# Router logits computed token-major, the choice chain regrouped, three row transfers and several waits moved

## The diff under test

- Logits: the token columns of `hT` become the stationary operand and the router's 16 columns the moving one, so that the logits of a tile come out token-major in `bank[4]`. The copy to `lgq` and the product with `fold` are gone.
- Choice: the first max and match_replace read the transposed affinities in PSUM, without the copy to `affT`. The scan's result is no longer multiplied by `selT` before the transpose; `selT` is transposed on its own, ahead of `cumT`, and the two are multiplied after. `select` does the two `is_equal` first and signals them, then the two products with the affinities.
- Rows: three of the four row transfers move from behind expert 1 to behind the last norm of the first block; the waits on them move or shrink.
- Group 0: the product `conv(1)` of group 0 moves ahead of the compression products; the waits on `st_sb` and `kc_sb` move from in front of the group loop into the group, behind its first projections.
- Start: `vecs` gets a semaphore of its own, and TensorE waits for the identity alone.

The other hunks only follow these (a name, and ScalarE and the load of slot 7 waiting on the new counts).

```diff
@@ -518,7 +517,7 @@
                     if s == 9:
                         sp.wait_ge(poolY_ps, PAIRS)
                     if s == 7:
-                        sp.wait_ge(route_ps, 2)
+                        sp.wait_ge(route_ps, 1)
                     r.load(s, strip_of(s, e, n))
 
             def paired(e, slots):
@@ -675,7 +674,7 @@
         def _(act):
             chain = Chain(act, act_chain)
             act.dma_start(consts[:, 0:P], a["consts"][:, 0:P]).then_inc(in_ident, 16)
-            act.dma_start(vecs[:, :], a["vecs"]).then_inc(in_ident, 16)
+            act.dma_start(vecs[:, :], a["vecs"]).then_inc(in_vecs, 16)
             act.dma_start(consts[:, P:NCONST], a["consts"][:, P:NCONST]).then_inc(in_tables, 16)
 
 
@@ -783,9 +782,7 @@
             expert(0)
             expert(1)
 
-            for c, n in enumerate(("norm_ple_post", "g_post_mix_2", "g_post_ffn_2")):
-                act.dma_start(grows[:, c, :], a[n][0].partition_broadcast(P)).then_inc(in_rows, 16)
-            act.dma_start(hgrow, a["ml_head_g_2"][0].partition_broadcast(P)).then_inc(in_rows, 16)
+            act.dma_start(grows[:, 0, :], a["norm_ple_post"][0].partition_broadcast(P)).then_inc(in_rows, 16)
             act.wait_ge(pT_ps, 1)
             act.activation(pT.rearrange("p k t -> p (k t)"), bank[6], ACT.Copy).then_inc(pT_sb, 1)
             for b in range(4):
@@ -828,6 +825,9 @@
                 for h in range(2):
                     act.wait_ge(x3_done, 2 * t + h + 1)
                     half_squares(4, x, t, h)
+            act.dma_start(hgrow, a["ml_head_g_2"][0].partition_broadcast(P)).then_inc(in_rows, 16)
+            for c, n in enumerate(("g_post_mix_2", "g_post_ffn_2")):
+                act.dma_start(grows[:, 1 + c, :], a[n][0].partition_broadcast(P)).then_inc(in_rows, 16)
 
 
             act.wait_ge(ga_ps, 1)
@@ -1009,9 +1009,9 @@
                 for _ in range(n):
                     mm(o[:, 0:a.shape[1]], a[:, 0:P], a)
 
-            pe.wait_ge(idle_in, 1)
+            pe.wait_ge(dve_chain, 1)
             idle(6, sA[:, 0, 0, :])
-            pe.wait_ge(in_ident, 32)
+            pe.wait_ge(in_ident, 16)
             for t in range(NT):
                 pe.wait_ge((in_x, in_x1)[t], 16)
                 tile_turn(x, 0, t)
@@ -1126,11 +1126,10 @@
 
             def logits(t):
                 for k in range(KC):
-                    c = k % 4
-                    if c == 0:
+                    if k % 4 == 0:
                         pe.wait_ge(hT_done, 5 + 2 * t + k // 4)
-                    ins = mm(bank[5][32 * c:32 * c + 32, t * P:(t + 1) * P], wr[:, k, :], hT[:, k, t * P:(t + 1) * P],
-                             k < 4, k >= 4)
+                    ins = mm(bank[4][:, t * EXPERTS:(t + 1) * EXPERTS], hT[:, k, t * P:(t + 1) * P], wr[:, k, 0:EXPERTS],
+                             k == 0, k == KC - 1)
                 return ins
 
             out_tile(1, 1, 0, KC // 2).then_inc(free[4], 1)
@@ -1144,19 +1143,17 @@
             pe.wait_ge(x1_done, 4)
             half_turn(x, 0, 1, 1)
             logits(1).then_inc(route_ps, 1)
-            pe.wait_ge(route_sb, 1)
-            for t in range(NT):
-                ins = mm(bank[4][:, t * 16:t * 16 + 16], lgq[:, t * P:(t + 1) * P], const("fold"))
-            ins.then_inc(route_ps, 1)
             idle(5, ident)
-            pe.wait_ge(route_sb, 3)
+            pe.wait_ge(route_sb, 2)
             for t in range(NT):
                 ins = pe.transpose(bank[5][0:EXPERTS, t * P:(t + 1) * P], lgE[:, t, :], ident)
             ins.then_inc(route_ps, 1)
             idle(22, ident)
-            pe.wait_ge(route_sb, 4)
-            for t in range(NT):
-                ins = pe.transpose(bank[6][:, t * 16:t * 16 + 16], cumT[:, t * P:(t + 1) * P], ident[0:EXPERTS, 0:EXPERTS])
+            for n, row in enumerate((selT, cumT)):
+                pe.wait_ge(route_sb, 3 + n)
+                for t in range(NT):
+                    ins = pe.transpose(bank[6][:, (2 * n + t) * EXPERTS:(2 * n + t + 1) * EXPERTS], row[:, t * P:(t + 1) * P],
+                                       ident[0:EXPERTS, 0:EXPERTS])
             ins.then_inc(route_ps, 1)
 
 
@@ -1178,6 +1175,8 @@
                         ins = mm(bank[3][32 * c:32 * c + 32, 0:256], sel[:, t, 0, :], xn[:, t, c * 256:(c + 1) * 256],
                                  t == 0, t == NT - 1)
                 ins.then_inc(xe_ps, 1)
+                if sel is not sele:
+                    pe.wait_ge(sel_done, 2)
                 for t in range(NT):
                     for c in range(4):
                         ins = mm(bank[2][32 * c:32 * c + 32, t * P:(t + 1) * P], sel[:, t, 1, :], ident)
@@ -1405,9 +1404,18 @@
                         for u in range(NT):
                             ins = mm(bank[4][:, T + u * 56:T + u * 56 + 56], gaT[:, u * P:(u + 1) * P], const("both"))
                         ins.then_inc(ga_ps, 1)
+            def conv(m, ks=range(KC)):
+
+                for k in ks:
+                    ins = mm(bank[7 - m][:, T:2 * T], tstrip[0][:, k, m * P:(m + 1) * P], hT[:, k, :], k == 0, k == KC - 1)
+                return ins
+
+            r.arrived(2, 1)
+            r.arrived(0, 1)
+            pe.wait_ge(kvc_sb, 1)
+            conv(1)
             pe.wait_ge(pe_sb, 1)
             pe.wait_ge(kvc_sb, 2)
-            r.arrived(2, 1)
             w1 = tslot[2].rearrange("p (l h) -> p l h", l=CMP_L)
             for l in range(CMP_L):
                 for m in range(2):
@@ -1418,16 +1426,7 @@
                         ins.then_inc(tfree[5], 1)
             ins.then_inc(cmp_ps, 1)
 
-            def conv(m, ks=range(KC)):
-
-                for k in ks:
-                    ins = mm(bank[7 - m][:, T:2 * T], tstrip[0][:, k, m * P:(m + 1) * P], hT[:, k, :], k == 0, k == KC - 1)
-                return ins
-
-            r.arrived(0, 1)
-            for m in range(2):
-                ins = conv(m)
-            ins.then_inc(proj_ps, 1)
+            conv(0).then_inc(proj_ps, 1)
 
             pe.wait_ge(em_sb, 1)
             for n, row in enumerate((aR, emR)):
@@ -1444,8 +1443,6 @@
                 for i in range(4):
                     ins = mm(bank[3][32 * i:32 * i + 32, g * HD:(g + 1) * HD], hidv[:, g, :], w2[:, HD:2 * HD])
             ins.then_inc(cmp_ps, 1)
-            pe.wait_ge(st_sb, 2)
-            pe.wait_ge(kc_sb, 2)
 
 
             def scores(g, hp):
@@ -1505,6 +1502,7 @@
 
                 pe.wait_ge(proj_sb, g * 7 + 1)
                 pe.nop(nofuse=True)
+                pe.wait_ge(st_sb, 1)
                 mm(bank[7][:, T:2 * T], const("ones", 4), negMd[:, bass.ds(g * T, T)]).then_inc(d_ps, 1)
 
                 for t in range(NT):
@@ -1515,6 +1513,8 @@
                 pe.wait_ge(proj_sb, g * 7 + 3)
                 pe.wait_ge(kx_swap, g * 32 + 32)
                 pe.nop(nofuse=True)
+                pe.wait_ge(st_sb, 2)
+                pe.wait_ge(kc_sb, 2)
                 scores(g, 0)
                 pe.wait_ge(d_in, g + 1)
                 r.arrived(1, 1)
@@ -1800,8 +1800,8 @@
                 for t in range(NT):
                     tile_gained(c, b0, t)
 
-            dve.memset(sA[:, 0, 0, :], 1.0).then_inc(idle_in, 1)
-            dve.wait_ge(in_ident, 32)
+            chain(dve.memset(sA[:, 0, 0, :], 1.0))
+            dve.wait_ge(in_vecs, 16)
             gained(0, 0)
 
             def qk_normed(j):
@@ -1859,8 +1859,6 @@
                                       bank[2 * t + h], ALU.add).then_inc(x1_done, 1)
                 tile_gained(2, 0, t)
             dve.wait_ge(route_ps, 1)
-            dve.tensor_copy(lgq, bank[5][:, 0:T]).then_inc(route_sb, 1)
-            dve.wait_ge(route_ps, 2)
             chain(dve.tensor_reduce(nmE, bank[4][:, 0:32].rearrange("p (t e) -> p t e", t=NT), AX, ALU.max, negate=True))
             dve.wait_ge(rs_done, 6)
             dve.tensor_tensor(nmE, nmE, rst[:, 4:6], ALU.mult).then_inc(route_sb, 1)
@@ -1868,26 +1866,31 @@
             dve.wait_ge(lg_exp, 1)
             chain(dve.reciprocal(smE, smE))
             dve.tensor_tensor(lgE, lgE, smE.unsqueeze(2).broadcast_to([P, NT, EXPERTS]), ALU.mult).then_inc(route_sb, 1)
+            dve.wait_ge(route_ps, 2)
+            for it in range(CAP // 8):
+
+                aff = affT if it else bank[5][0:EXPERTS, 0:T]
+                chain(dve.max(m8, aff))
+                chain(dve.match_replace(affT, m8, aff, -1.0))
+            dve.tensor_scalar(selT, affT, 0.0, None, ALU.is_lt).then_inc(route_sb, 1)
+            dve.wait_ge(route_sb, 3)
+            dve.tensor_tensor_scan(cumT, onesT, selT, 0.0, ALU.mult, ALU.add).then_inc(route_sb, 1)
             dve.wait_ge(route_ps, 3)
-            chain(dve.tensor_copy(affT, bank[5][0:EXPERTS, 0:T]))
-            for it in range(CAP // 8):
-
-                chain(dve.max(m8, affT))
-                chain(dve.match_replace(affT, m8, affT, -1.0))
-            chain(dve.tensor_scalar(selT, affT, 0.0, None, ALU.is_lt))
```

(24 more changed lines are left out.)

## The computation

```python
def expert_choice_ffn(h, w_router, w_gate, w_up, w_down):
    cap = EC_CAPACITY * S // N_EXPERTS                    # 32
    aff = jax.nn.softmax(jnp.einsum('bsd,de->bse', h, w_router).astype(jnp.float32), axis=-1)
    gates, idx = lax.top_k(aff.transpose(0, 2, 1), cap)
    xe = h[bidx, idx]
    a = jnp.einsum('becd,edf->becf', xe, w_gate)
    b = jnp.einsum('becd,edf->becf', xe, w_up)
    ye = jnp.einsum('becf,efd->becd', jax.nn.silu(a) * b, w_down)
    return jnp.zeros_like(h).at[bidx, idx].add(ye * gates[..., None].astype(h.dtype))
```

## Baseline

| what | value |
|---|---|
| median of 3 runs | 1666.66 us |
| the profiled execution's own time | 1666.4 us |
| its span | 1664.6 us |
| busy over the span | PE 1346.3 us (81%), DVE 512.6, ACT 188.5, POOL 39.2 |
| 88 to 111 us (end of attention, out projection) | PE busy 23.0 of 23.0 us, DMA share 0.39 |
| 119.37 to 133.3 us (choice chain, gather, first slot of expert 0) | PE busy 11.76 of 13.93 us (44 + 18 filler products among it), DMA share 0.68 |
| 166 to 1030 us (experts) | PE busy 572.5 of 864 us, DMA share 1.00, 431 GB/s |
| 1030 to 1070 us | PE busy 35.1 of 40 us, DMA share 0.93 |
| 1070 to 1110 us (start of block two) | PE busy 38.3 of 40 us, DMA share 0.23 |
| 1110 to 1664 us | PE busy 544.3 of 554 us, DMA share 0.36 |
| idle of PE ahead of the experts' products | 248.8 us, ended by the landing of `in_experts` |
| landing of the four rows after their issue at 212.9 to 214.7 us | 15.7, 26.4, 37.0 and 46.9 us |

### One profiled run, no edit

How to read it: one execution, slowest core, us unless ns; L and a number is a source line. 1 busy time by engine, 2 the same in 40 slices (tenths; PEclk the granted TensorE clock), 3 DMA queues, 4 the chain that set the end, 5 groups by cost and what they waited for, 6 DMA issues and landing times. The chain is left out here.

```text
span 1664.6 us, 21143 instructions
## 1 busy us (share of the span) xinstructions
PE 1346.3 (81%) x8808; PEld 777.4 (47%) x8808; DVE 512.6 (31%) x1055; ACT 188.5 (11%) x496; POOL 39.2 (2%) x104
## 2 busy tenths in 40 slices
PE   9998566666667656765666679999999999999997
PEld 5553121121113111311122123688888999599953
DVE  3432011011101101100110110445555664467875
ACT  2320010000000000000000000214443000100000
POOL 1100000000000000000000000000000000000000
PEclk9999797788779878988888899999999999999999
DMA  9668999999999999999999999613342442444332
GB/s 401 267 252 363 430 428 434 428 431 430 434 426 434 429 430 436 430 429 430 433 430 428 433 430 427 289 67 115 117 167 87 177 179 75 195 153 152 126 142 85
DMA packets 30621, 517.98 MB, mean 311 GB/s; under 512 B 3425, under 2 KB 4449, under 8 KB 7137
## 3 DMA queue, kind: packets, MB, share of 16 engines
q1 hardware_dynamic: 28640, 514.01, 73.9%
q10 hardware_dynamic: 1920, 3.10, 0.5%
HBM read 515.53 MB, written 1.05 MB: 310 GB/s over the span
## 5 line engine op out<-in xcount | busy, mean ns | idle before, releaser
L982 PE MATMUL ps<-ring,scr 128*32 128x512 f32 (+2 forms) x3130 | 472.6, 731 | 254.3 <-DMA ring<-in_experts 248.8
L982 PEld LDWEIGHTS ps<-ring,scr 128*32 128x32 f32 (+1 forms) x3130 | 121.9, 132 | 579.9 <-issue 296.0
L982 PE MATMUL ps<-turned_T,ring 128*128 128x128 f32 (+1 forms) x1760 | 245.2, 299 | 1.8 <-DVE scr L2057 1.0
L982 PEld LDWEIGHTS ps<-turned_T,ring 128*128 128x128 f32 x1760 | 227.4, 192 | 15.3 <-issue 5.5
L982 PE MATMUL ps<-scr 128*128 128x128 f32 (+10 forms) x876 | 163.4, 381 | 16.9 <-DVE scr L1916 12.2
L982 PEld LDWEIGHTS ps<-scr 128*128 128x128 f32 (+4 forms) x876 | 92.7, 178 | 82.4 <-issue 43.9
L982 PE MATMUL ps<-ring,turned_T 128*128 128x128 f32 (+3 forms) x512 | 128.9, 410 | 0.3 <-DMA ring<-in_w_in 0.2
L1909 DVE SCALAR_TENSOR_TENSOR scr<-scr,ps 128x512 f32<-128x512 f32 x16 | 11.0, 687 | 302.2 <-PE ps L982 302.2
L982 PEld LDWEIGHTS ps<-ring,turned_T 128*128 128x128 f32 x512 | 82.1, 191 | 44.3 <-issue 32.0
L1919 DVE TENSOR_TENSOR x<-x,ps 128x512 f32<-128x512 f32 x60 | 41.2, 687 | 194.9 <-PE ps L982 194.9
L1907 DVE SCALAR_TENSOR_TENSOR scr<-scr,ps 128x512 f32<-128x512 f32 x16 | 11.0, 687 | 224.5 <-ACT scr L770 224.5
(11 more groups left out here) (309 smaller groups left out, 1028.7 us busy)
## 6 DMA issues: line engine op xcount, KB each, us to landing
ring<-in_experts SPq DMA_DIRECT2D x69, 4096.0 KB, 23.3
ring<-in_experts SPq DMA_DIRECT2D x50, 2048.0 KB, 22.0
ring<-in_w_ffn_in SPq DMA_DIRECT2D x11, 2048.0 KB, 7.8
ring<-in_w_merge SPq DMA_DIRECT2D x10, 2048.0 KB, 7.8
ring<-in_w_ffn_down SPq DMA_DIRECT2D x11, 1024.0 KB, 4.8
ring<-in_w_out SPq DMA_DIRECT2D x4, 2048.0 KB, 25.6
ring<-in_w_ml SPq DMA_DIRECT2D x4, 2048.0 KB, 7.7
ring<-in_w_nsa SPq DMA_DIRECT2D x4, 2048.0 KB, 7.8
```

The source lines that it names most:

```text
L982: return pe.matmul(o, l, rr, start=start, stop=stop)
```

## Forecast, written ahead of the run

Stretches were costed by their own limits, the DMA engines in the expert stream and PE in group 0. Router 0.5, rows 3.3, group 0 1.6 and start 0.2 sum to 5.6 us, giving 1661.1 us, range 1657.5 to 1665.0.

## Timing with the edit

The kernel needs nearly the same time, 0.36% less.

| kernel | median | lowest to highest | runs |
|---|---|---|---|
| before | 1666.56 us | 1666.3 to 1672.29 | 8 |
| after | 1661.74 us | 1660.68 to 1663.39 | 8 |

The medians differ by 4.8 us or 0.3%. The ratio after to before is 0.9964, with a 95% interval of 0.9952 to 0.9976, so the kernel after is faster. Lone runs 5 to 6 us above their fellows, like the 1672.29, occur with kernels on either side; they are not left out of the ratios and widen the intervals, while the medians hardly feel them, so sizes are taken from medians here. The spread matters too: seven of the eight runs before lie within 0.4 us, while the eight after lie over 2.7 us, and the profiled one, 1663.39 us with a span of 1661.6, is the slowest of them.

A forecast was written before the change was run, and what follows sets the result against it.

The forecast's parts named there:

- the queue's share of the engines: Expert stream: queue q10's 1.84 MB took 3.1% of 150 us, 4.65 us; the three rows leaving, 1.31 MB, save 3.3 us.
- The rows are free where they go: The three moved row transfers go where the DMA share is 0.23, into a gap of ScalarE, and should cost nothing.
- The fear: Strongest way to slower: rows land 40 us or more after issue, GpSimd stages group 0 some 10 us late; near 1669 us.
- Group 0, two closed waits of TensorE for 1.6 us: Group 0: convolution product fills 0.73 us before the compression products, first projection no longer waits 0.98 us; 1.6 us gained.
- The start, where TensorE no longer waits for the vectors, 0.2 us: Start: transposes no longer wait for the vectors, but the first projection soon waits for its weights; 0.2 us gained.
- The router, 0.5 us faster: Router: the choice chain before expert 0 frees its first slot gets about 0.5 us shorter net, gained at the end.
- together this part loses 0.6 us: Router logits: dropping copy and fold saves 1.1 us, but 16 turned loads take 1.8 us instead of 0.65; 0.6 us lost.
- the forecast's own terms: Router: logits lose 0.6 us; dropped copy and product 0.4 us each against a 0.2 multiply; gather starts 0.4 us sooner.

## Looking back

### Why the prediction came out near, and which of its steps failed

The main cause of the outcome, 4.8 us less, is the three row transfers that left the expert stream. Where the 16 experts' weights stream at 431 GB/s with all DMA engines busy, TensorE waits for them, so each transfer less in the stretch is time. With these transfers moved and nothing else changed, the kernel went from 1666.56 to 1663.34 us, 3.2 us less. The forecast was 3.3 us, worked out from the queue's share of the engines. Most of the rest, 1.9 us, is two waits of TensorE that closed at the start of group 0.

- **The rows are free where they go: right in effect, by another reading.** The forecast put them where the DMA share is 0.23. They were issued at 1068.3 to 1069.6 us, when the share was still 1.01, in the last loads of the full stretch; the share fell to 0.59 by 1074 to 1076 us. The fear was that they would land 40 us or more after issue and hold up group 0. They landed 5.3 to 7.5 us after issue, by 1077 us, and GpSimd first reads one at 1103 us. In the middle of the full stream the same transfers took 26 to 47 us.
- **Group 0, two closed waits of TensorE for 1.6 us: right, a little small.** With only `conv(1)` and the waits of group 0 moved, the kernel took 1664.64 us, 1.9 less. The two waits that the forecast named add up to 1.71 us and not to 1.6, and each was worth slightly more from start to start: 0.80 us for 0.73, and 1.06 for 0.98.
- **The start, where TensorE no longer waits for the vectors, 0.2 us: nothing that shows.** In the trace after, the transposes start at 6.46 us, 6.36 before, and the first projection at 8.53, 8.45 before, because the warm-up products in front took 5.49 us instead of 4.24. In the trace of the whole change with wide logits products they took 4.39 us; there the transposes start at 5.41 us, and the first projection, at 8.33, has waited 1.01 us for its weights. So the weights end this wait, as was forecast, and some 0.1 us is left of the gain. The start was not run alone; rows, group 0 and the router with wide products sum to 5.53 us against 5.51 measured together, which leaves nothing for it.
- **The router, 0.5 us faster: this step failed.** With the router's part alone the kernel took 1666.81 us in the median, 0.25 more than before, with runs from 1665.85 to 1668.45; by medians that can't be told from before, but six of the ten runs are slower than the median before, and by up to 1.9 us. What failed was the price of turning the operands round, "together this part loses 0.6 us". It holds at full clock: with the logits left expert-major and the choice chain regrouped the kernel took 1665.59 us, and with token-major logits of 128 moving columns 1666.17. The whole part then gains 0.4 us, which is also what the forecast's own terms add up to (it said 0.5). But it priced every product at the speed of before. The new products have 16 columns to move behind each load of 128; while the second 16 of them ran the granted clock fell to half, and it stayed there for 6 us and more. Everything on TensorE in this stretch then ran slower, among it the 44 fillers, put there to bridge a wait: 4.99 us became 6.58, and the transposes that VectorE waited for stood behind them. In the traces of the router part alone the gather began at 130.8 us with 16 moving columns and at 128.5 us with 128, and the DMA stream, which waits for expert 0, began as much later (135.4 against 133.0 us). With the moving operand widened to 128 columns, and besides only the places of the results in PSUM changed, the clock stayed at 1.00 and the kernel took 1666.17 us in nearly every run.

The Trainium skill (TensorE: Matmul & The Clock Gate, Part 1) says that the slow clock is the default state and that activity releases it, and its table of states has two levels. The traces agree with the two levels: windows in which the clock doesn't change stand at 1.00 or at 0.50, and those of 0.81, 0.71 and 0.98 lie where it falls or rises. The same page, in its section LDWEIGHTS (loading the stationary operand), gives a load as its columns divided by 1.2 in ns; an estimate from that is 107 ns for 128 columns and 27 for 32. The traces agree within about a tenth: 1.86 us for 16 loads is 116 ns each, and 0.38 us for 16 is 24 ns.

The total came out at 1661.74 us against 1661.1 forecast, inside the range, because the failed step was small beside the two that held, and in part by luck: the run of the whole change whose trace shows the full loss took 1663.39 us, and had the clock fallen so in every run the miss would have been 2.3 us. Without the clock's loss the whole change was measured too: with wide logits it took 1661.06 us. Two of the eight runs with narrow ones, 1660.68 and 1660.89 us, were faster than that, which suggests that a narrow form that kept its clock would be slightly better still.

What stays open: why the clock falls fully in some runs, partly or not at all in others. Only profiled runs show the clock of a stretch, and both profiled runs with narrow logits, 1663.39 us for the whole change and 1668.45 for the router part alone, were the slowest of their kind. That in the faster runs the clock fell later, for a shorter time or never is inferred from their times and from the form with wide products, not read from a trace. Nor does a run show why products with 16 moving columns lower the clock while TensorE's records show it busy.

### What to carry to other kernels

In a stretch where the DMA engines are saturated, price each transfer by its share of the engines; a gain vector broadcast to 128 partitions cost about as much there as weights of that size (3.2 us for 1.31 MB, against 3.0 by bytes), and nothing where the stream ran out and its reader came 26 us later. After putting the wide operand on the stationary side, read the granted clock behind the new products: here it fell to half behind 32 products with 16 moving columns and held with 128, though TensorE looked as busy in either. Fillers queued ahead of a latency-bound step then ran at the lower clock in front of it. Look at the spread of the runs as well as the median: 2.7 us where the kernel before had 0.4 was the first sign of the clock, and widening the moving operand behind the same loads was a cheap test of it.

### What the hardware showed that was not expected

- Products of 16 and of 128 moving columns take nearly the same time behind a load of 128 columns (1.86 and 1.95 us for 16), but only the narrow ones were followed by a half clock, 0.50 from 120 to 126 us, with TensorE busy 2.00 of 2.00 us when it fell.
- The ten times of one and the same program, the router part alone, fell into three heaps (1665.9, 1666.9 and 1668.4 us), while the form with wide products had one (nine of ten runs within 0.35 us).
- VectorE's max over 16x256 took 0.42 us from PSUM and 0.42 us from SBUF, so the copy in front of it bought nothing.
- A 512 KB row took 6 to 8 us to land at the end of the stream; in the full stream, where four were queued behind one another, each landed 10.4 to 11.2 us after the one before. The last, of 256 KB, took as long as those of 512 KB; the queue's view counts 144 packets for the one row that stayed and 576 for all four, so here the time went with packets rather than bytes. The Trainium skill (DMA: Bandwidth & Descriptors, Queues, rings and completion order) says that an engine takes turns between its queues packet by packet; the landings at 15.7, 26.4, 37.0 and 46.9 us agree with a queue that gets only a part of the engines, 9.8% of their time from 214 to 261 us.
